# In-projection of a hybrid encoder layer: the other half of the tokens first, inputs laid out in long runs, diagonals moved, recurrent weights scaled ahead of the first tile

## The chip, the cores and the metric

One Trainium2 chip, eight cores. Each core holds one half (2,048 tokens, "own") of one of the four sequences and computes the layer's output for it. It also projects the other half of its sequence, because keys, values and the recurrence need all 4,096 tokens. The cores don't exchange anything. The metric is device microseconds of the slowest core, the median of the executions.

## The reference, cut to what matters

```
hn = rms_norm(h, mix_norm)
z = hn @ w_in                                  # 1024 -> 1792 columns
q, k, v, xr, xg = split(z, 512, 128, 128, 512, 512)
q = axial_rope(rms_norm(q per head)); k = axial_rope(rms_norm(k per head))
y_attn = softmax(q k^T / 8) v                  # bidirectional, 8 query heads, 2 key heads
xc = depthwise_conv4(xr) + conv_b              # centred
hr = rglru(xc, forward) + rglru(xc, backward)
y = concat(rms_norm(y_attn), rms_norm(hr * gelu(xg)))
h = h + y @ w_out
h = h + relu(rms_norm(h) @ w_up)^2 @ w_down
h = h + sigmoid(rms_norm(h) @ w_gate) * (p @ w_ple_proj)
out = rms_norm(h)
```

The other half of a sequence needs only k, v and xr: its q and xg are never used.

## The kernel before, in words

Everything is one program with an in-order instruction stream for each engine; semaphores order the engines. It has three stages: the in-projection, the recurrence (convolution, gates, scans), and the attention, beside which the output projection and the MLP of the own tokens run.

**In-projection.** Tokens go in 8 blocks of 512, each block in 4 tiles of 128 (t = 0 to 31). `own(blk)` says which blocks are own: 0 to 3. For each tile TensorE runs `qkv(t)`: 8 matmuls of 512 columns (q, own only) and 8 of 256 (k and v). For each block it runs `fm_group(blk, j, n)`, 8 matmuls of 512 columns that give 128 channels feature-major: j = 0 to 3 are xr (every block), j = 4 to 7 are xg (own only), so an own tile has two groups and another tile one. `qk_transpose(t)` turns the rotated q and k (5 small matmuls own, 1 otherwise). Once a block come `ssq(blk)`, 8 matmuls of ones on the squares of x for the RMS norm, and `cols(blk)`, which turns the result into columns. `ssq(blk + 1)` stands at the end of block blk.

**The other engines.** ScalarE squares (`part1`), copies V, takes roots, copies q and k out of PSUM (`part2`), and computes the squares of the next block (`squares`). In blocks whose successor is 5 to 7, GpSimd computes half of these squares, 4 in a row. VectorE does the norm sums, the scaling and half of the rotation, evicts every feature-major group (`fm_out`), and makes the rotation's tables for the next block (`tabs`). GpSimd rotates q and k of own tiles (`rotate`).

**Weights and inputs.** SyncE's queue loads the f32 input weights in 24 pieces of one row chunk each (`wsq` q, k and v; `wsf` xr; `wsg` xg), in rows of 2 or 3 KB, and the rotation tables in rows of 256 bytes. GpSimd's queue loads x, block by block, with a cast to bf16 on the way, in rows of 2 KB. ScalarE scales `wsq` by the norm's weight into `winq` and later `wsg` into one half of `winf`. VectorE scales `wsf` into the other half of `winf` after `part2(0)`. GpSimd issues x of block 1 only after these, and x of block 2 after tile 1.

**Around the end.** `diagonals(cc)` writes the weight matrices of the convolution (5 per chunk on VectorE and 5 on ScalarE) at tiles 24 to 31. The first `conv` on TensorE waits for all feature-major evictions. `gelu()` (4 instructions on ScalarE) runs after tile 30's copies. GpSimd issues 20 DMAs (`wbf<-wst`, the later weights cast to bf16 in DRAM) once its in-projection work is over.

Of the kernel before, what the change touches and what calls it, by code (L numbers as in the profile page):

```python
# [5 lines left out]
F32 = mybir.dt.float32  # L6
# [200 lines left out]
def build_program():  # L207
# [5 lines left out]
    xT_d = din("xT", [D, S_FULL])  # L213
    pT_d = din("pT", [256, TOK])
    w_in = din("w_in", [D, D_IN])
    ropeC = din("ropeC", [S_FULL, 64])
    ropeS = din("ropeS", [S_FULL, 64])
# [7 lines left out]
    w_in_v = w_in.rearrange("(c p) n -> p c n", p=128)  # L225
    xT_v = xT_d.rearrange("(c p) n -> p c n", p=128)
# [55 lines left out]
    tabC = [A2.take(f"tabC{i}", 256, F32) for i in range(2)]  # L282
    tabS = [A2.take(f"tabS{i}", 256, F32) for i in range(2)]

    A3 = Place(nc, g0, y0_at)
    wsq = [A3.take(f"wsq{c}", 768, F32) for c in range(8)]

    wsf = [T(nc, f"wsf{c}", 512, F32, r0 + c // 2 * 8256 + c % 2 * 2048) for c in range(8)]
    wsg = [T(nc, f"wsg{c}", 512, F32, r0 + c // 2 * 8256 + 4160 + c % 2 * 2048) for c in range(8)]
# [71 lines left out]
    def sem(name):  # L361
# [5 lines left out]
    d_wsq, d_wsf, d_wsg = ([sem(f"d_wsq{c}") for c in range(8)], [sem(f"d_wsf{c}") for c in range(8)],  # L367
                           [sem(f"d_wsg{c}") for c in range(8)])
# [28 lines left out]
    def own(blk):  # L397
        return blk < 4


    def fm_before(blk):
        return 8 * blk if blk <= 4 else 32 + 4 * (blk - 4)

    with nc.Block() as block:
# [3 lines left out]
        def _(e):  # L408
            def tabs(blk):
                sl, gl = blk % 2, blk * 512  # L410
                if blk >= 2:

                    e.wait_ge(s_tab, blk - 1)
                e.dma_start(out=tabC[sl].v(0, [[64, 4], [1, 64]]),
                            in_=ropeC[gl:gl + 512, :].rearrange("(t p) f -> p t f", p=128)).then_inc(d_tab[sl], 16)
                e.dma_start(out=tabS[sl].v(0, [[64, 4], [1, 64]]),
                            in_=ropeS[gl:gl + 512, :].rearrange("(t p) f -> p t f", p=128)).then_inc(d_tab[sl], 16)
# [3 lines left out]
            for c in range(8):  # L421
                if c == 3:

                    e.wait_ge(d_x0[0], 16)
                e.dma_start(out=wsq[c].full(), in_=w_in_v[:, c, 0:768]).then_inc(d_wsq[c], 16)
            tabs(0)
            for c in range(8):

                e.dma_start(out=wsf[c].full(), in_=w_in_v[:, c, 768:1280]).then_inc(d_wsf[c], 16)
            for c in range(8):  # L430
                e.dma_start(out=wsg[c].full(), in_=w_in_v[:, c, 1280:D_IN]).then_inc(d_wsg[c], 16)
            for blk in range(1, 8):
                tabs(blk)


            def x_load(tb):
                if tb >= 2:

                    e.wait_ge(d_out, 8 * 16 * (tb - 1))
                e.dma_start(out=H[tb % 2].v(0, [[512, 8], [1, 512]]),  # L440
                            in_=xT_v[:, :, tb * 512:(tb + 1) * 512]).then_inc(d_hx[tb % 2], 16)
# [31 lines left out]
        def _(e):  # L473
            q = Count(q_pool)

            def x_load(blk):
                e.dma_start(out=xT[blk % 3].v(0, [[512, 8], [1, 512]]),
                            in_=xT_v[:, :, blk * 512:(blk + 1) * 512]).then_inc(d_xT[blk % 3], 16)
# [4 lines left out]
            for half in range(2):  # L483
                e.dma_start(out=xT[0].v(2048 * half, [[512, 4], [1, 512]]),
                            in_=xT_v[:, 4 * half:4 * half + 4, 0:512]).then_inc(d_x0[half], 16)
# [12 lines left out]
            e.wait_ge(s_winf, 8)  # L498
            x_load(1)

# [8 lines left out]
            def rotate(t):  # L509
# [18 lines left out]
                e.wait_ge(s_cp, t + 1)  # L528
# [7 lines left out]
            for t in range(32):  # L536
                blk, i = t // 4, t % 4
                if 4 <= blk < 7 and i == 1:
                    squares(blk + 1)
                if own(blk):  # L540
                    rotate(t)
                if t == 1:
                    x_load(2)
                if t == 3:

# [121 lines left out]
        def _(e):  # L667
# [4 lines left out]
            def ssq(blk):  # L672

                e.wait_ge(s_sqx, blk + 1)
                if blk >= 5:
                    e.wait_ge(s_sqp, blk - 4)
# [24 lines left out]
            def fm_group(blk, j, n):  # L701
                if n == 0:
                    e.wait_ge(s_winf, 8)
                if n == 4:
                    e.wait_ge(s_wing, 8)
                if n >= 2:
                    e.wait_ge(s_fme, n - 1)
                for c in range(8):
                    i_ = mm(PS(4 + n % 2, 0, [[1, 512]]), winf.c(c * 1024 + j * 128, c * 1024 + (j + 1) * 128),
# [3 lines left out]
            def qkv(t):  # L713
# [11 lines left out]
                for c in range(8):  # L725
                    if t == 0:
                        e.wait_ge(s_winq, c + 1)
# [13 lines left out]
            for n in range(4):  # L741
                fm_group(0, n, n)
            qkv(2)
            qk_transpose(0)
            qkv(3)
            qk_transpose(1)
            for n in range(4, 8):
                if n == 7:
                    ssq(1)
                fm_group(0, n, n)  # L750
            for t in range(4, 32):
# [5 lines left out]
                if own(blk):  # L757
# [3 lines left out]
                else:  # L761
                    fm_group(blk, i, n + i)
                    qk_transpose(t - 2)
                if blk < 7 and i == 3:
                    ssq(blk + 1)
            qk_transpose(30)
# [166 lines left out]
            for s in STEPS:  # L933
# [9 lines left out]
                elif k == 2:  # L943
                    qk_transpose(31)
# [43 lines left out]
        def _(e):  # L988
# [21 lines left out]
            def squares(blk, half):  # L1010
# [7 lines left out]
                if half or blk >= 5:  # L1018
# [18 lines left out]
            def part1(t):  # L1037
# [10 lines left out]
                if 1 <= blk < 4 and i >= 2:  # L1048
                    squares(blk + 1, i - 2)
                elif 4 <= blk < 7 and i == 1:  # L1050
# [736 lines left out]
```

## Time and profile before

| | |
|---|---|
| median of 3 executions | 1415.72 us (1414.38 to 1415.86) |
| profiled execution | 1415.92 us, of which the span on its slowest core (3) is 1414.4 us |
| cores' spans | 1405.3 to 1414.4 us |
| TensorE busy | 1233.0 us, 87% |
| in-projection | first matmul 23.4 us, first convolution matmul 218.0 us |
| recurrence, up to the attention's first exponentials | about 218 to 387 us |
| attention and all that follows | about 387 us to the end |

A window row gives for one stretch its length, each engine's busy time with its number of instructions, the granted TensorE clock as a share of 2.4 GHz, the busy share of the 16 DMA engines, and what they moved in GB/s. A timeline row gives start, duration, engine, line, operation, output and inputs, count, and in brackets how long the engine had been idle and what released it.

### The profile page before, as it was taken

To read this page: it belongs to the slowest core of one execution; us is meant where nothing else is said; L and a number is where in the kernel's file an instruction comes from. 1 tells how busy PE (TensorE), PEld (TensorE's weight loads), DVE (VectorE), ACT (ScalarE), POOL (GpSimd) and SP (SyncE) were. 2 spreads that over 40 slices of the span, in tenths; PEclk is the share of its full clock that TensorE was granted. 3 is DMA by queue.
4 is the path that set the end of the run, shared out by engine and by line. 5 is a ranking of instruction groups with operands and counts; after the bars stand their busy time and mean duration, and the time that the engine had idled before them with its cause. 6 is when DMAs were issued, how large, how long until landed. Compare 5 with 4: busy or idle time off the path is not lost.

```text
span 1414.4 us, 35753 instructions; the slowest of 8 cores (1405.3 to 1414.4 us)
## 1 busy us (share of the span) xinstructions
PE 1233.0 (87%) x13688; PEld 520.0 (37%) x13688; DVE 610.4 (43%) x870; ACT 907.1 (64%) x1123; POOL 457.6 (32%) x456
## 2 busy tenths in 40 slices
PE   3799998577277779999998999999889999999996
PEld 1355553232022223444433344443333433444442
DVE  1668864889951212322215342221624321364226
ACT  4444567979899998656667766666777677230014
POOL 1445541121102204432123743221364321246312
PEclk9899999888599999999999999999999999999998
DMA  8722459999910061322231342522124242345441
GB/s 187 145 38 38 77 74 106 117 106 114 110 31 1 1 209 38 109 105 91 92 117 36 98 150 92 179 93 91 61 70 151 90 152 82 129 140 195 149 149 60
DMA packets 45235, 144.03 MB, mean 102 GB/s; under 512 B 13456, under 2 KB 22800, under 8 KB 34192
## 3 DMA queue, kind: packets, MB, share of 16 engines
q1 hardware_dynamic: 32480, 110.29, 22.8%
q0 software_dynamic: 12592, 31.46, 18.3%
q8 instruction: 115, 1.88, 0.5%
q14 instruction: 48, 0.39, 0.1%
HBM read 164.81 MB, written 29.36 MB: 137 GB/s over the span
## 4 chain that ended last, share of the span: by engine, by line
PE 69%; ACT 13%; issue 7%; DVE 7%; DMA 2%; POOL 1%; DVEq 0%; ACTq 0%; SPq 0%; POOLq 0%
PE ps L669 69%; ACT PT L992 7%; ACT la L992 2%; DMA xT<-xT 1%; ACT L999 1%; ACT lr L992 1%; DVE HF L1475 1%; DMA tabS<-ropeS 1%; DVE xc L1293 1%; DVE gz L1296 1%; DVE H L1296 1%; DVE gz L1290 0%; DVE li L1290 0%; POOL xcb L576 0%; DVE li L1296 0%
## 5 line engine op out<-in xcount | busy, mean ns | idle before, releaser
L992 ACT ACTIVATE PT<-ps,misc 128x1024 bf16<-128x1024 f32 x512 | 536.4, 1125 | 193.9 <-PE ps L669 193.8
L669 PE MATMUL ps<-hb,ring 128*32 128x512 bf16 (+1 forms) x3648 | 230.8, 386 | 7.7 <-DVE gz L1290 7.1
L669 PE MATMUL ps<-AT,ring 128*32 128x512 bf16 (+1 forms) x3040 | 233.3, 379 | 0.0
L669 PE MATMUL ps<-QT,KT 64*128 64x512 bf16 x1024 | 170.8, 389 | 65.7 <-ACT PT L992 60.4
L669 PE MATMUL ps<-PT,VX 128*32 128x512 bf16 x3072 | 217.6, 389 | 0.4
L481 POOL TENSOR_TENSOR AT<-rl 128x512 bf16<-128x512 f32 x128 | 137.9, 1079 | 182.2 <-DVE rl L1293 181.7
L1293 DVE TENSOR_SCALAR rl<-ps 128x512 f32<-128x512 f32 x128 | 88.3, 691 | 204.9 <-PE ps L669 201.7
L1290 DVE TENSOR_TENSOR gz<-ps,rr 128x512 f32<-128x512 f32 x64 | 44.2, 690 | 280.9 <-PE ps L669 278.4
L669 PEld LDWEIGHTS ps<-AT,ring 128*32 128x32 bf16 (+1 forms) x3040 | 106.4, 97 | 115.0 <-issue 1.7
L669 PEld LDWEIGHTS ps<-hb,ring 128*32 128x32 bf16 (+1 forms) x3648 | 103.9, 98 | 117.1 <-issue 18.5
L669 PEld LDWEIGHTS ps<-QT,KT 64*128 64x128 bf16 x1024 | 38.0, 94 | 196.8 <-issue 196.8
L669 PEld LDWEIGHTS ps<-PT,VX 128*32 128x32 bf16 x3072 | 61.2, 96 | 123.2 <-issue 94.4
L669 PE MATMUL ps<-xT,winf 128*128 128x512 bf16 x384 | 95.3, 395 | 10.5 <-DVE winf L1293 6.0
L481 POOL TENSOR_TENSOR sqn<-H 128x512 f32<-128x512 f32 x49 | 50.9, 1039 | 158.1 <-DVE H L1290 131.0
L669 PE MATMUL ps<-XR,dg 128*128 128x512 bf16 x320 | 75.1, 395 | 6.6 <-ACT la L992 6.3
L992 ACT ACTIVATE hbl<-H,prm 128x512 bf16<-128x512 f32 x16 | 11.4, 721 | 106.2 <-DVE H L1290 106.2
L669 PE MATMUL ps<-hbl,ring 128*128 128x512 bf16 x320 | 70.5, 379 | 0.0
L669 PE MATMUL ps<-xcb,wbd 128*128 128x512 bf16 x96 | 32.1, 473 | 40.8 <-POOL xcb L576 23.7
L576 POOL CAST xcb<-xc 128x1024 bf16<-128x1024 f32 x16 | 27.2, 1700 | 124.5 <-DVE xc L1293 108.4
L481 POOL TENSOR_TENSOR ysq<-y 128x512 bf16<-128x512 f32 x16 | 16.6, 1039 | 157.1 <-DVE y L1290 157.1
L669 PE MATMUL ps<-winq,xT 128*128 128x256 bf16 (+1 forms) x384 | 62.7, 314 | 0.0
L669 PEld LDWEIGHTS ps<-xT,winf 128*128 128x128 bf16 x384 | 37.5, 101 | 51.7 <-issue 17.4
(136 smaller groups left out, 1440.6 us busy)
## 6 DMA issues: line engine op xcount, KB each, us to landing
ring<-wbf SPq DMA_DIRECT2D x80, 1024.0 KB, 4.8
wbf<-wst POOLq DMA_DIRECT2D x20, 1024.0 KB, 103.0
H<-xT SPq DMA_DIRECT2D x4, 2048.0 KB, 12.6
xT<-xT POOLq DMA_DIRECT2D x7, 1024.0 KB, 9.0
out<-H SPq DMA_DIRECT2D x24, 256.0 KB, 6.9
wsq<-w_in SPq DMA_DIRECT2D x8, 384.0 KB, 8.6
wsf<-w_in SPq DMA_DIRECT2D x8, 256.0 KB, 9.0
wsg<-w_in SPq DMA_DIRECT2D x8, 256.0 KB, 9.6
```

The costliest lines, as they stand in the source:

```text
L481: return e.tensor_tensor(out=out, in0=in_, in1=in_, op=ALU.mult)
L576: e.tensor_copy(out=xcb[n % 4].full(), in_=xc[n % 4].full()).then_inc(s_xcb, 1)
L669: return e.matmul(out, lhsT=lhsT, rhs=rhs, start=start, stop=stop)
L992: return e.activation(out=out, in_=in_, func=func, **kw)
L999: e.preload_act_table_set(TABLES[names[0]])
L1290: return e.tensor_tensor(out=out, in0=in0, in1=in1, op=op)
L1293: return e.tensor_scalar(out=out, in0=in0, scalar1=s1, scalar2=None, op0=op0)
L1296: return e.scalar_tensor_tensor(out=out, in0=in0, scalar=scalar, in1=in1, op0=op0, op1=op1)
L1475: e.tensor_tensor_scan(out=o_, data0=a_, data1=u_, initial=init, op0=ALU.mult, op1=ALU.add).then_inc(s_scan, 1)
```

## The change

- The other half comes first: `own(blk)` is now blk >= 4. Blocks 0 to 3 are the other tokens, blocks 4 to 7 the own ones. `first_token` maps a block to its tokens.
- x, the weights and the rotation tables are laid out by the host so that a partition reads one run: x 16 KB (8 KB for each half of the first block), weights 4 KB in 14 pieces, both tables together 2 KB.
- Of the weights, only k and v (1 MB) are loaded ahead of block 0, then xr. q and xg follow behind x of block 1, and ScalarE scales them in blocks 2 and 3, two pieces a tile.
- VectorE scales the xr weights ahead of the first tile: 6 pieces before `part1(0)`, 2 behind it. x of blocks 1 and 2 is issued as soon as half of the xr weights landed.
- GpSimd computes half of the squares for blocks 1 to 4 instead of 5 to 7.
- The last block is now an own one: its xg groups follow behind tile 31. Both last copies come ahead of `gelu()`, which waits for all 48 evictions.
- VectorE's diagonals 1 to 3 move out of tiles 27 to 31, in between the first convolutions.
- The own x of the residual is loaded in 16 KB runs too.

```diff
-        return blk < 4
+        return blk >= 4
+    def first_token(blk):
+        return (blk + 4) % 8 * 512
     def fm_before(blk):
-        return 8 * blk if blk <= 4 else 32 + 4 * (blk - 4)
+        return 4 * blk if blk <= 4 else 16 + 8 * (blk - 4)
...
+            for k in range(2):
+                e.dma_start(out=wsk.c(k * 1024, k * 1024 + 1024), in_=w_kv[:, k * 1024:k * 1024 + 1024]).then_inc(d_wsk[k], 16)
             tabs(0)
+            e.wait_ge(d_x0[0], 16)
+            for k in range(4):
+                e.dma_start(out=wsf[k].full(), in_=w_xr[:, k * 1024:k * 1024 + 1024]).then_inc(d_wsf[k], 16)
+            tabs(1)
+            e.wait_ge(d_xT[1], 16)
+            tabs(2)
+            for k in range(4):
+                e.dma_start(out=wsq.c(k * 1024, k * 1024 + 1024), in_=w_q[:, k * 1024:k * 1024 + 1024]).then_inc(d_wsq[k], 16)
+            tabs(3)
+            for k in range(4):
+                e.dma_start(out=wsg[k].full(), in_=w_xg[:, k * 1024:k * 1024 + 1024]).then_inc(d_wsg[k], 16)
...
             def x_load(blk):
-                e.dma_start(out=xT[blk % 3].v(0, [[512, 8], [1, 512]]),
-                            in_=xT_v[:, :, blk * 512:(blk + 1) * 512]).then_inc(d_xT[blk % 3], 16)
+                r = first_token(blk) // 4
+                e.dma_start(out=xT[blk % 3].full(), in_=xT_d[r:r + 128, :]).then_inc(d_xT[blk % 3], 16)
...
-            e.wait_ge(s_winf, 8)
+            e.wait_ge(d_wsf[1], 16)
             x_load(1)
+            x_load(2)
...
-                if 4 <= blk < 7 and i == 1:
+                if blk < 4 and i == 1:
                     squares(blk + 1)
...
-            for n in range(4):
-                fm_group(0, n, n)
-            qkv(2)
...
+            fm_group(0, 0, 0)
+            for t in range(2, 32):
...
+            for j in range(4, 8):
+                if j == 6:
+                    qk_transpose(30)
+                fm_group(7, j, fm_before(7) + j)
+            qk_transpose(31)
...
-                if t == 1:
-
-                    for c in range(8):
-                        e.wait_ge(d_wsg[c], 16)
-                        act(winf.c(c * 1024 + 512, c * 1024 + 1024), wsg[c].full(), AF.Copy,
+                if blk == 2:
+                    for c in (2 * i, 2 * i + 1):
+                        e.wait_ge(d_wsq[c // 2], 16)
+                        act(winq.c(c * 768, c * 768 + 512), wsq.c(c * 512, c * 512 + 512), AF.Copy,
+                            scale=prm.c(P_MIX + c, P_MIX + c + 1)).then_inc(s_winq, 1)
+                if blk == 3:
+                    for c in (2 * i, 2 * i + 1):
+                        e.wait_ge(d_wsg[c // 2], 16)
+                        act(winf.c(c * 1024 + 512, c * 1024 + 1024), wsg[c // 2].c(c % 2 * 512, c % 2 * 512 + 512), AF.Copy,
                             scale=prm.c(P_MIX + c, P_MIX + c + 1)).then_inc(s_wing, 1)
...
+            part2(31)
             gelu()
-            part2(31)
...
+            def recurrent_weights(c):
+
+                e.wait_ge(d_wsf[c // 2], 16)
+                ts(winf.c(c * 1024, c * 1024 + 512), wsf[c // 2].c(c % 2 * 512, c % 2 * 512 + 512), prm.c(P_MIX + c, P_MIX + c + 1), ALU.mult).then_inc(s_winf, 1)
+
             tabs(0)
+            for c in range(6):
+                recurrent_weights(c)
             part1(0)
+            recurrent_weights(6)
+            recurrent_weights(7)
             part2(0)
...
             conv(0)
+            diagonals(1)
             conv(1)
+            diagonals(2)
+            diagonals(3)
             conv(2)
```

## Rows read from the trace of the kernel before

**Rows 1.** The page's busy times (busy, share of the span, instructions).

```profile
PE 1233.0 (87%) x13688; PEld 520.0 (37%) x13688; DVE 610.4 (43%) x870; ACT 907.1 (64%) x1123; POOL 457.6 (32%) x456
```

**Rows 2.** Windows by block: all before block 1, then blocks 1, 4, 5, 6, 7.

```profile
23.00:72.30 49.30, 37.96 (x162) 17.23 (x163) 24.02 (x47) 25.48 (x51) 16.84 (x26) 0.86 0.79 175
...
72.30:100.40 28.10, 28.10 (x165) 15.32 (x164) 20.44 (x32) 12.03 (x32) 12.51 (x13) 1.00 0.25 41
...
156.70:173.30 16.60, 13.99 (x84) 8.33 (x83) 14.15 (x26) 9.41 (x30) 8.72 (x9) 0.90 0.45 69
173.30:188.60 15.30, 15.22 (x94) 8.99 (x93) 8.93 (x27) 8.26 (x29) 5.97 (x6) 1.00 0.52 87
188.60:203.50 14.90, 14.13 (x85) 8.08 (x84) 10.94 (x31) 10.41 (x36) 4.41 (x5) 1.00 0.37 36
203.50:217.60 14.10, 11.94 (x77) 7.35 (x76) 10.50 (x36) 9.64 (x37) 10.58 (x21) 1.00 0.93 113
```

**Rows 3.** Timeline of the start, up to the first feature-major group.

```profile
17.94 2.19 ACT L992 ACTIVATE sqx<-xT 128x512 bf16<-128x512 bf16 x4 [8.64 <-DMA xT<-xT]
21.08 2.19 ACT L992 ACTIVATE sqx<-xT 128x512 bf16<-128x512 bf16 x4 [0.95 <-DMA xT<-xT]
...
23.17 6.82 ACT L992 ACTIVATE winq<-wsq,prm 128x768 bf16<-128x768 f32 x8
...
23.41 3.57 PE L669 MATMUL ps<-sqx,ones 128*128 128x512 bf16 x8 [23.41 <-ACT sqx L992]
...
36.95 3.25 DVE L1293 TENSOR_SCALAR winf<-wsf,prm 128x512 bf16<-128x512 f32 x8
...
40.35 4.85 PE L669 MATMUL ps<-xT,winf 128*128 128x512 bf16 x11 [6.01 <-DVE winf L1293]
```

**Rows 4.** One wait of TensorE, 0 to 430 us (total, times, longest).

```profile
PE ps L669 <- DVE GX L1290: 4.5, 1, 4.5
```

**Rows 5.** Windows with weight loads alone, then with one x load alone.

```profile
36.00:40.75 4.75, 0.40 (x2) 0.15 (x3) 4.61 (x12) 0.00 (x0) 0.00 (x0) 0.83 1.01 356
...
87.00:91.00 4.00, 4.00 (x27) 2.27 (x26) 3.20 (x6) 2.02 (x4) 2.99 (x4) 1.00 1.20 195
```

**Rows 6.** DMA issues between 30 and 75 us: x of blocks 1, 2 (KB, us to landing).

```profile
xT<-xT POOLq DMA_DIRECT2D x2, 1024.0 KB, 12.2
```

**Rows 7.** Timeline of block 4, where GpSimd squares beside VectorE.

```profile
161.94 4.79 DVE L1290 TENSOR_TENSOR sq<-qn,GCk 128x128 f32<-128x128 f32 x1 [0.17 <-DVE qn L1290]
162.54 4.03 POOL L481 TENSOR_TENSOR sqx<-xT 128x512 bf16<-128x512 bf16 x4
...
166.65 0.28 DVE L1290 TENSOR_TENSOR t<-qn,GSk 128x128 f32<-128x128 f32 x1
...
169.00 0.27 PE L699 MATMUL ps<-identb,qr 128*128 128x128 bf16 x1 [2.54 <-ACT KT L992]
```

**Rows 8.** The xg weights' scaling on ScalarE (ns min/median/max, first and last start).

```profile
L992 ACT ACTIVATE winf<-wsg,prm x8: 705/706/707, 41.6 to 45.9; 128x512 bf16<-128x512 f32 x8
```

**Rows 9.** Timeline of TensorE at a block's end and at the in-projection's end.

```profile
186.92 1.89 PE L669 MATMUL ps<-sqx,ones 128*128 128x512 bf16 x8
188.65 1.04 PE L669 MATMUL ps<-winq,xT 128*128 128x256 bf16 x8
...
217.60 0.22 PE L699 MATMUL ps<-identb,qr 128*128 128x128 bf16 x1 [1.83 <-ACT KT L992]
218.04 8.81 PE L669 MATMUL ps<-XR,dg 128*128 128x512 bf16 x40 [0.23 <-issue]
```

**Rows 10.** Timeline of GpSimd and ScalarE behind the in-projection.

```profile
204.46 9.96 POOL L566 DMA_DIRECT2D wbf<-wst  x20
...
219.50 7.31 ACT L992 ACTIVATE GX<-GX 128x2048 bf16<-128x2048 bf16 x4
...
224.06 1.04 POOL L576 CAST xcb<-xc 128x1024 bf16<-128x1024 f32 x1 [9.63 <-DVE xc L1293]
...
231.76 1.11 ACT L992 ACTIVATE la<-ps,misc 128x1024 f32<-128x1024 f32 x1 [4.48 <-PE ps L669]
```

More of the change, by code:

```diff
@@ L674, in ssq @@
                 e.wait_ge(s_sqx, blk + 1)
[L675 to L676 removed]
+                if 1 <= blk <= 4:
+                    e.wait_ge(s_sqp, blk)
                 if blk:
@@ L756, in _ @@
                     cols(blk)
-                if own(blk):
+                if own(blk) and blk < 7:
                     fm_group(blk, 2 * i, n + 2 * i)
@@ L1096, in _ @@
                 part1(t)
-                if t == 1:
-                    for c in range(8):
-                        e.wait_ge(d_wsg[c], 16)
-                        act(winf.c(c * 1024 + 512, c * 1024 + 1024), wsg[c].full(), AF.Copy,
+                if blk == 2:
[7 more added lines that the diff above has]
+                        act(winf.c(c * 1024 + 512, c * 1024 + 1024), wsg[c // 2].c(c % 2 * 512, c % 2 * 512 + 512), AF.Copy,
                             scale=prm.c(P_MIX + c, P_MIX + c + 1)).then_inc(s_wing, 1)
-                if blk == 0 and i >= 2:
-                    part2(t - 2)
-                    squares(1, i - 2)
+                if t == 3:
+                    part2(1)
+                    squares(1, 0)
                 if blk < 7 and i == 3:
                     logs(blk + 1)
-                if t >= 4:
+                if t >= 2 and t != 3:
                     part2(t - 2)
@@ L1418, in _ @@
                 part1(t)
-                if own(blk):
+                if own(blk) and blk < 7:
                     fm_out(blk, 2 * i, n + 2 * i)
+                elif blk:
+                    fm_out(blk, i, n + i)
                 else:
-                    fm_out(blk, i, n + i)
+                    fm_out(0, i - 1, i - 1)
                 part2(t)
-                if own(blk):
+                if own(blk) and blk < 7:
                     fm_out(blk, 2 * i + 1, n + 2 * i + 1)
+                elif t == 3:
+                    fm_out(0, 3, 3)
                 if i == 2 and blk < 7:
                     tabs(blk + 1)
-                if t >= 25 and t % 2:
-                    diagonals((t - 25) // 2)
+                if t == 25:
+                    diagonals(0)
+            for j in range(4, 8):
+                fm_out(7, j, fm_before(7) + j)
             def conv(n):
@@ L1688, in prep_inputs @@
     cols = np.concatenate([qcols, kcols, np.arange(640, D_IN)])
-    w_in_p = np.ascontiguousarray(w_in[:, cols])
+    w_in_p = w_in[:, cols].reshape(8, 128, D_IN).transpose(1, 0, 2)
+    part = lambda lo, hi: np.ascontiguousarray(w_in_p[:, :, lo:hi].reshape(128, 8 * (hi - lo)))
     gqp, gqs = _perm_sai(f(inp["q_norm"])[0])
```

133 lines of the change are left out of this document (54 added, 79 removed).

## The prediction, made before the changed kernel ran

> **What bounds the kernel now.** I read the page first: TensorE is busy 87% of the span [rows 1], but that is a mean over three stages. The change touches only the first stage, so I read the in-projection by windows of one block each [rows 2], then the timeline of its start [rows 3], the waits [rows 4], the DMA [rows 5, 6] and its end [rows 9, 10].
>
> The reader is to see three things. First, an own block is pure TensorE work: block 1 takes 28.10 us with TensorE busy all of it, and blocks 2 and 3 repeat it. VectorE has 20 to 23 us of work in it and ScalarE 12 to 14, so both fit under it. Second, the blocks of the other half are shorter and not as full: 16.60, 15.30, 14.90 and 14.10 us for 4, 5, 6 and 7. Third, the part before block 1 is poor: 49.30 us with 37.96 busy and the clock at 0.86 of 2.4 GHz, after 23.4 us in which TensorE does nothing [rows 2, 3]. An own block should cost 28.1, so the start loses some 20 us beyond the load of x. It waits 6.01 us for the xr weights, whose scaling VectorE starts only at 36.95 [rows 3], and 4.5 us for evictions that wait for the xg weights [rows 4]. After each wait its matmuls run at 1.2 GHz: the 11 behind the first wait take 4.85 us.
>
> The sum is made on the profiled execution (1415.92 us, span 1414.4). The median of the runs is 1415.72, 0.2 us below it.
>
> **Part 1, until x is there (0 us).** Both halves of x of block 0 are needed for the first ssq. Their squares start at 17.94 and 21.08, and ssq at 23.41 [rows 3]. Do long runs bring them earlier? The window with one x load alone moves 195 GB/s as written in bf16, which is 390 GB/s read in f32, from 2 KB rows; weights alone come at 356 GB/s, also from 2 KB rows [rows 5]. So both kinds seem bound by bytes, not by the length of a row. The bytes ahead are about as many as before: x 2.1 MB read, and on the other queue 1.5 MB (k and v weights 1.05, tables 0.26, constants 0.18) where there were 1.3 (three q, k, v pieces and the constants). I take 0. The bounds: 4 us earlier, if rows of 8 KB let the 3.6 MB come at rows 5's 356 GB/s with little ramp, and 1 us later by the added 0.2 MB.
> The Trainium skill ("DMA: Bandwidth & Descriptors", section "Why small descriptors are slow") gives a fixed overhead of about 3 cycles for a packet, 27% at 256 bytes; by that, 2 KB rows (64 beats) already lose only 4 to 5%, so x would gain 0.3 us, and only the rotation tables gain much. Rows 5 agree with the first.
>
> **Part 2, block 0 (20 us, where there were 49).** From 23.4: ssq 3.4 us at the low clock; qkv(0) only k and v, 8 matmuls of 256 columns at 0.21 us (half of the 0.43 that each of the 8 ssq matmuls of 512 takes in 3.4 us [rows 3]), 1.7; the norm's logarithm hides in it; cols 1.0; qkv(1) 0.9. That is 30.4. The k and v scaling on ScalarE is a third of 6.82 us of columns plus its fixed part, about 3.4, done before TensorE asks. The xr weights (2.1 MB) are issued at 17.9, behind the first half of x, and at 350 GB/s are there by 26; six of eight scalings (3.25 us for 8, so 0.41 each [rows 3]) are then done, and the last two wait behind part1(0), to 31.7. The first group ends at 32. The rest of the block is 3 groups of 1.73 (8 ones-matmuls start to start, 186.92 to 188.65 [rows 9]), two qkv of 0.87, transposes, and ssq 1.73: 9 us. It must also wait for x of block 1: issued at 22.5, when half the xr weights landed; the x loads beside other traffic took 12.2 us [rows 6], so 34 to 35, and then 4.03 us of GpSimd's squares [rows 7] to 39. With the chain of small operations and VectorE held up by these squares (next part) I put 3 us on top: block 1 starts at 44. Bounds 40 and 50.
>
> **Part 3, other blocks 1 to 3 (50 us).** The nearest rows are blocks 4 to 6, which have the same matmuls, GpSimd's squares included: 16.60, 15.30, 14.90, mean 15.6 [rows 2]. To ScalarE the change adds in blocks 2 and 3 8 scalings each, 8 x 0.63 = 5.0 us (8 from 41.6 to 45.9 start, 0.71 each alone [rows 8]), on 8.3 to 10.4 us of its own in a block of 15 [rows 2]. It fits, but tightly, as the chain of each tile passes ScalarE four times: 1.5 us for each of the two. The sum is 46.8 + 3.0 = 49.8, so block 4 starts at 93.8. The squares of block 2 stand inside `part1(5)` and hold ScalarE until x of block 2 landed: issued at 23.5 it lands by 43 to 47, squares needed at 47. That just fits. Bounds: 13.4 a block (qkv 3.5, groups 6.9, ssq and cols 2.7, transposes 0.3), and 18 a block.
> Why not 13.4? In block 4 a VectorE operation of 128x128 took 4.79 us, where the next of its kind took 0.28, while GpSimd squared for 4.03 us, and TensorE then stood 2.54 us [rows 7] with the clock at 0.90 over the block [rows 2]. This now happens up to four times instead of three.
> The Trainium skill ("SBUF — State Buffer", section "Who interferes with whom") says that a VectorE instruction with two SBUF inputs contends with a GpSimd instruction that reads SBUF, each locking the other out. The trace agrees with 4.79 against 0.28 us. If the rule strikes every block as it did block 4 (16.6 us), blocks 1 to 3 take 49.8 before the scaling in place of 46.8, and the sum is 3 us later: a step towards rival B.
>
> **Part 4, own blocks (112 us).** Blocks 4, 5, 6 at 28.1: 84.3. Block 7 has no ssq behind it: 28.1 - 1.73 = 26.4. Then the first convolution waits for the last eviction, 0.69 and a latency, 1.1; before it waited 1.83 us for a key copy [rows 9]. Sum 111.8. VectorE's first diagonals (1.07 us) fall in an own tile where it is busy 23.4 of 28.2 us: hidden. The q and xg weights must be there by 93: x of blocks 2 to 4 and the two weights are 10.9 MB with tables, 31 us at 350 GB/s, from 34 to 65. Covered by 28 us.
>
> **Part 5, behind it (0 us).** The diagonals between convolutions take 1.07 and 2.14 us of a VectorE that there waits 3 us for TensorE. If that cover were gone they would cost 2 us at most. `gelu` starts with the first convolution as before; its 7.31 us end 4.5 us before the gates [rows 10]. GpSimd's 20 weight DMAs, 9.96 us to issue, used to be over before the first convolution; now they follow rotate(31), about 3 us before it, and the first cast `xcb` comes at +8 instead of +6 us. The gates need it at +13 [rows 9, 10]: hidden by some 4 us; without this cover 2 us. Everything later shifts as it stands.
>
> **Sum.** New first convolution: 23.4 + 20.6 + 49.8 + 111.8 = 205.6 us; before 218.0 [rows 9]. Gain 12.4 us: 1415.9 - 12.4 = 1403.5, and 1403.3 against the median. I say 1403.
>
> **Rivals.**
> *A, the long runs speed the start.* x of block 0 lands 4 us earlier and x of the next blocks too, so blocks 1 to 3 lose their waits and take 15.5 us with the scaling: another 4 + 3 x 1.1 = 7.3 us, 1396. For it: only 3.4 MB came in the first 18 us, far below 356 GB/s, so something but bytes costs there. Against: 2 KB rows reach the full rate later [rows 5].
> *B, the first half is starved.* x loads, weights and doubled ScalarE work come in the shortest blocks; each wait drops the clock. Blocks 1 to 3 take 18 and block 0 24: 3 x 1.4 + 3.4 = 8 us given back, 1411. For it: rows 6 and 7.
> *C, slower.* One mechanism: blocks 0 to 3 run at 1.2 GHz throughout, because the tile's chain over ScalarE (scaling included) and VectorE leaves a gap in every tile. The 13.4 us of matmuls then take 26 a block, blocks 1 to 3 take 78 instead of 50: 28 lost, 12 gained, 1431; at 22 us a block it is 1419. It decides at an average other block of 16.6 + 12.4/3 = 20.7 us. Against: blocks 5 and 6 with the same chain hold clock 1.00 [rows 2].
> *D, no change:* the start's saving is eaten whole, 1415.
>
> **How the numbers follow.** A tells by its own price, B by its own. Forecast (1397 to 1408): 0.55. A (below 1397): 0.17. B (1408 to 1413): 0.15. D 0.05. C 0.08. Less than 0.2% (2.8 us) is about what a measurement of this kernel can't tell from no change. Faster 0.87, same 0.05, slower 0.08. The range 1391 to 1411 leaves out a few in 100 below and D, C and a piece of B above.
>
> **What would show each step.** The first ssq at 23 us (part 1), earlier by A. The first `xT,winf` matmul at 30 instead of 40 us; block 1 at 44; block 4 at 94 with a mean of 16.6 us a block and clock near 0.95; own blocks at 28.1; the first convolution at 206, and the first exponentials 12 us earlier than 387. I am wrong if ScalarE or DMA waits fill blocks 1 to 3, if own blocks exceed 28.1 because of x, or if the stage behind grows through GpSimd's later casts.

## The result, and the profile after

| | before | after |
|---|---|---|
| median of the runs | 1415.94 us | 1399.99 us (1398.43 to 1402.51) |
| ratio after / before | | 0.9877 [0.9839, 0.9916] |
| profiled execution, its slowest core | 1415.92 us, core 3, span 1414.4 us | 1402.51 us, core 6, span 1401.0 us |
| first ssq, first xr group, first convolution matmul, on that core | 23.41, 40.35, 218.04 us | 22.06, 28.41, 203.73 us |
| first exponentials | 387.16 us | 372.55 us |

The kernel is 1.2% faster. In some executions of any kernel here the cores of one die show a lower granted clock and the time is longer: such runs of the kernel before, at 1432 to 1434 us, stay in the ratios of e3 to e6 and e8 to e11 below, shift them by 0.2 to 0.4% and widen them, and the profiled executions of e7 and e11 are such too, so medians and starts are compared there.

Between the slowest cores of the two profiled executions the gain is made ahead of the first convolution: 14.3 us there, 14.6 at the first exponentials, and 13.4 at the end of the span. They are different cores, though. In the mean of all eight the first convolution comes 11.9 us earlier (214.3 before, 202.4 after), the first matmul of queries and keys 13.4 (372.4 and 358.9), and the end of the span 14.2 (1410.2 and 1396.0). So most of the gain lies ahead of the convolution, and 1 to 2 us come in the recurrence; their cause was not looked for. The page's busy times hardly moved against [rows 1], so the gain is idle time that went away, not work:

```profile
span 1401.0 us, 35725 instructions; the slowest of 8 cores (1390.2 to 1401.0 us)
...
PE 1226.5 (88%) x13643; PEld 518.1 (37%) x13688; DVE 615.1 (44%) x870; ACT 906.0 (65%) x1127; POOL 460.2 (33%) x460
```

The windows by block answer to [rows 2], with the order of the blocks reversed. The columns are those of [rows 2]; the first window is all of block 0, then come the other blocks 1, 2, 3 and the own blocks 4 to 7.

```profile
22.00:46.49 24.49, 18.42 (x89) 9.49 (x91) 14.84 (x34) 10.76 (x34) 5.81 (x7) 0.93 1.00 215
46.49:59.93 13.44, 13.23 (x83) 8.15 (x84) 7.26 (x22) 7.88 (x27) 4.62 (x5) 1.00 0.98 267
59.93:75.06 15.13, 13.84 (x83) 8.08 (x84) 10.86 (x28) 12.06 (x36) 4.76 (x5) 1.00 0.55 118
75.06:89.56 14.50, 13.82 (x83) 8.09 (x84) 9.44 (x27) 11.94 (x37) 4.09 (x4) 1.00 0.44 92
89.56:117.26 27.70, 27.43 (x155) 14.87 (x157) 20.74 (x36) 13.80 (x36) 12.46 (x21) 1.00 0.26 51
117.26:145.40 28.14, 27.88 (x163) 15.31 (x165) 23.48 (x36) 13.95 (x36) 15.96 (x17) 1.00 0.22 45
145.40:173.54 28.14, 27.93 (x162) 15.32 (x165) 25.27 (x41) 16.84 (x46) 16.60 (x17) 1.00 0.20 20
173.54:203.73 30.19, 27.14 (x164) 15.10 (x166) 24.60 (x37) 15.05 (x45) 22.87 (x28) 1.00 0.04 7
```

The blocks of the other half are now nearly full: 13.44, 15.13 and 14.50 us at clock 1.00, where [rows 2] have 16.60 us at 0.90 for the first of them. Two blocks are worse than forecast: block 0 (24.49 us with 18.42 busy) and the last (30.19 with 27.14 busy). TensorE's matmuls have three kinds of waits above 0.5 us in all up to 215 us (total, times, longest), and the first kind counts the 22.06 us before the first ssq as well:

```profile
PE ps L667 <- ACT sqx L989: 28.0, 2, 22.1
...
PE ps L667 <- DVE GX L1291: 2.9, 2, 1.8
...
PE ps L697 <- ACT KT L989: 1.5, 2, 1.1
```

The waits of [rows 3] and [rows 4] for weights are gone. A new one stands at the end of block 0. First TensorE's timeline there, to be read beside [rows 3], then VectorE's, ScalarE's and GpSimd's:

```profile
22.06 3.57 PE L667 MATMUL ps<-sqx,ones 128*128 128x512 bf16 x8 [22.06 <-ACT sqx L989]
...
28.41 1.89 PE L667 MATMUL ps<-xT,winf 128*128 128x512 bf16 x8
...
35.54 1.89 PE L667 MATMUL ps<-xT,winf 128*128 128x512 bf16 x8
43.39 3.05 PE L667 MATMUL ps<-sqx,ones 128*128 128x512 bf16 x7 [5.96 <-ACT sqx L989]
```

```profile
35.06 1.08 DVE L1291 TENSOR_TENSOR sq<-qn,GCk 128x128 f32<-128x128 f32 x1 [0.17 <-DVE qn L1291]
36.06 1.12 DVE L1291 TENSOR_TENSOR t<-qn,GSk 128x128 f32<-128x128 f32 x1
37.29 0.94 DVE L1291 TENSOR_TENSOR qr<-sq,t 128x128 bf16<-128x128 f32 x1
38.15 1.26 DVE L1291 TENSOR_TENSOR GCk<-tab,gq 128x256 f32<-128x256 f32 x1
39.33 0.41 DVE L1291 TENSOR_TENSOR GSk<-tab,gq 128x256 f32<-128x256 f32 x1
39.67 0.27 DVE L1339 TENSOR_REDUCE sst<-sq 128x2 f32<-128x128 f32 x1
```

```profile
40.03 0.29 ACT L989 ACTIVATE sst<-sst,colE 128x2 f32<-128x2 f32 x1 [4.95 <-DVE sst L1339]
...
40.69 2.17 ACT L989 ACTIVATE sqx<-xT 128x512 bf16<-128x512 bf16 x4
```

```profile
34.95 4.17 POOL L480 TENSOR_TENSOR sqx<-xT 128x512 bf16<-128x512 bf16 x4 [9.38 <-DMA xT<-xT]
```

x of block 1 is there at 34.95, when GpSimd starts its half of the squares. Beside it VectorE's operations of 128x128 take 0.94 to 1.12 us instead of some 0.3 [rows 7], so its sum `sst` for tile 3 comes at 39.67. ScalarE's half of the squares is queued in order behind the root of that sum: it starts at 40.69, though its input was there 5.7 us earlier. TensorE idles 5.96 us and then runs ssq at the low level of its clock: 3.05 us for the first 7 matmuls and 3.27 for all 8, where 8 take 1.89 in [rows 9].

The end of the last block answers to [rows 9, 10]. This is the timeline of four engines:

```profile
197.97 1.27 DVE L1291 TENSOR_TENSOR GX<-ps,sb 128x512 bf16<-128x512 f32 x2
...
198.79 3.61 PE L667 MATMUL ps<-xT,winf 128*128 128x512 bf16 x15 [1.85 <-DVE GX L1291]
...
200.47 9.89 POOL L564 DMA_DIRECT2D wbf<-wst  x20
...
203.73 8.60 PE L667 MATMUL ps<-XR,dg 128*128 128x512 bf16 x38 [1.05 <-DVE GX L1291]
204.85 7.31 ACT L989 ACTIVATE GX<-GX 128x2048 bf16<-128x2048 bf16 x4
```

The convolution waits for the last eviction as forecast (1.05 us). The other wait, 1.85 us, wasn't forecast: VectorE evicts the xg groups only when it is through with tile 31's normalising and rotation. GpSimd's 20 weight DMAs start 3.3 us before the convolution, and TensorE doesn't lose by it: from the first convolution matmul to the first one of queries and keys it is 158.1 us before and 157.8 after on these cores, 158.1 and 156.6 in the mean of eight.

### The profile page after: what moved, and what is told of

It reads as the page before. It is cut to its first block, busy times and chain, and to the rows that moved or that the text cites. A ratio compares the mean times of both kernels' runs of the same rounds, so it can differ in the third digit from the quotient of the medians.

```text
span 1401.0 us, 35725 instructions; the slowest of 8 cores (1390.2 to 1401.0 us)
## 1 busy us (share of the span) xinstructions
PE 1226.5 (88%) x13643; PEld 518.1 (37%) x13688; DVE 615.1 (44%) x870; ACT 906.0 (65%) x1127; POOL 460.2 (33%) x460
## 3 DMA queue, kind: packets, MB, share of 16 engines
q0 software_dynamic: 5552, 31.46, 17.8%
## 4 chain that ended last, share of the span: by engine, by line
PE 72%; ACT 14%; issue 7%; DVE 5%; DMA 1%; POOL 1%; ACTq 0%; DVEq 0%; POOLq 0%
PE ps L667 71%; ACT PT L989 7%; ACT la L989 2%; ACT lr L989 1%; ACT L996 1%; DMA xT<-xT 1%; DVE HF L1482 1%; DVE gz L1297 1%; DVE H L1297 1%; DVE xc L1294 0%; ACT sqx L989 0%; DVE gz L1291 0%; POOL xcb L574 0%; DVE yan L1297 0%; DVE fgh L1291 0%
## 5 line engine op out<-in xcount | busy, mean ns | idle before, releaser
L667 PE MATMUL ps<-xT,winf 128*128 128x512 bf16 x373 | 88.4, 379 | 2.7 <-DVE GX L1291 1.8
L667 PE MATMUL ps<-xcb,wbd 128*128 128x512 bf16 x96 | 33.6, 494 | 41.2 <-POOL xcb L574 23.1
L574 POOL CAST xcb<-xc 128x1024 bf16<-128x1024 f32 x16 | 27.5, 1721 | 113.7 <-DVE xc L1294 110.2
L612 POOL TENSOR_TENSOR sumh<-sumh,sqn 128x512 f32<-128x512 f32 x42 | 54.1, 1287 | 6.0
## 6 DMA issues: line engine op xcount, KB each, us to landing
wsq<-w_q SPq DMA_DIRECT2D x4, 512.0 KB, 17.8
```

The source lines that it names most:

```text
L574: e.tensor_copy(out=xcb[n % 4].full(), in_=xc[n % 4].full()).then_inc(s_xcb, 1)
L612: q.on(e.tensor_tensor(out=sum_h.full(), in0=sum_h.full(), in1=sq_n[d % 2].full(), op=ALU.add))
L667: return e.matmul(out, lhsT=lhsT, rhs=rhs, start=start, stop=stop)
```

## The experiments

Every kernel is the changed one with one edit, unless said. Its ratio is to the kernel before on the same chip: e3 to e6, e8 and e9 ran on one chip, the others from c0 on on another. Where the intervals are wide, I read the starts on all eight cores of the profiled execution, as their mean:

| kernel | ratio | median us | first ssq | ssq of block 1 | first convolution |
|---|---|---|---|---|---|
| before | 1 | 1415.94 | 22.2 | 64.8 | 214.3 |
| changed | 0.9877 [0.9839, 0.9916] | 1399.99 | 20.6 | 41.7 | 202.4 |
| c0, changed again | 0.9889 [0.9874, 0.9904] | 1400.62 | 21.1 | 41.1 | 202.1 |
| e1, x in short runs | 0.9932 [0.9920, 0.9945] | 1405.69 | 21.9 | 43.2 | 205.9 |
| e2, q weights first | 0.9921 [0.9909, 0.9934] | 1403.96 | 21.0 | 47.1 | 206.7 |
| e3, squares early | 0.9830 [0.9768, 0.9891] | 1396.63 | 20.4 | 37.5 | 196.4 |
| e4, ScalarE squares | 0.9830 [0.9769, 0.9891] | 1397.21 | 20.4 | 38.2 | 197.9 |
| e5, diagonals in tiles | 0.9905 [0.9869, 0.9940] | 1405.66 | 20.4 | 41.1 | 209.1 |
| e6, weights scaled late | 0.9871 [0.9804, 0.9937] | 1400.67 | 20.5 | 44.3 | 204.5 |
| e7, before with long x | 0.9984 [0.9974, 0.9993] | 1413.56 | 20.8 | 64.6 | |
| e8, eviction early | 0.9845 [0.9784, 0.9905] | 1398.89 | 20.2 | 40.6 | 200.7 |
| e9, e3 and e8 | 0.9817 [0.9749, 0.9885] | 1394.87 | 20.6 | 37.8 | 196.1 |
| e10, all in short runs | 0.9874 [0.9812, 0.9935] | 1401.19 | 23.4 | 43.6 | 204.1 |
| e11, before with moved diagonals | 1.0010 [0.9942, 1.0077] | 1432.35 | 22.0 | 65.0 | 213.6, six cores |

For "before", e7 and e11 the ssq of block 1 stands behind an own block 0, so that column compares the other kernels alone. e7's first convolution is left out: its cores ran at a granted clock of 0.92 to 0.95.

One more measure is sharper than the means. When x comes differs from core to core, and with it every start. But from the ssq of block 4, at the end of block 3, to the first convolution each of the 64 profiled cores of the changed kernel, c0, e1 to e4, e6 and e10 takes 115.9 us (115.89 to 115.94). So what an edit of the start costs or gains is all there at the ssq of block 4, and what an edit of the end does is read from this stretch alone: e8 and e9 take 115.2 (115.13 to 115.18), e5 takes 123.1 (122.7 to 124.3).

**c0, the changed kernel again, as the reference.**

> The changed kernel again, as the control of the runs beside it. The theory (the first half's order lets the in-projection end 12 us earlier, everything behind it shifts) expects 0.988 to 0.991 of before, and a first convolution matmul at 199 to 205 us on every core, where before had 212 to 218.

It gave 0.9889 [0.9874, 0.9904], and first convolutions at 200.5 to 205.9 us, one core later than expected. e1, e2 and e7 ran beside it on the same chip, so their medians are compared with its 1400.62.

**e1: x in rows of 2 KB, as before; the weights stay in long runs.** The own x of the residual, read much later, goes back to 2 KB rows with it.

```diff
-                r = first_token(blk) // 4
-                e.dma_start(out=xT[blk % 3].full(), in_=xT_d[r:r + 128, :])
+                r = first_token(blk)
+                e.dma_start(out=xT[blk % 3].v(0, [[512, 8], [1, 512]]), in_=xT_v[:, :, r:r + 512])
```

> The changed kernel with x in DRAM as before, so that x loads read rows of 2 KB. Theory (loads are bound by bytes): the first ones-matmul within 1 us of the changed kernel's 22.1, x of block 1 lands within 1 us of 34.9, total within 0.2% of the changed kernel. Rival (long runs carry part of the gain): the first ones-matmul 2 us later or more, and a total 3 to 6 us above the changed kernel.

It is 5.1 us slower than c0, 3.8 of them in the mean first convolution; the rest was not traced, and the residual's x may have part in it. The theory that only bytes count fell. The DMA issues between 34 and 50 us show how; first the changed kernel's, then e1's (KB, us to landing):

```profile
wsq<-w_q SPq DMA_DIRECT2D x4, 512.0 KB, 17.8
...
xT<-xT POOLq DMA_DIRECT2D x1, 1024.0 KB, 16.3
```

```profile
wsq<-w_q SPq DMA_DIRECT2D x4, 512.0 KB, 10.7
...
xT<-xT POOLq DMA_DIRECT2D x1, 1024.0 KB, 26.0
```

With short rows this x, that of block 3, lands 10 us later (means of eight cores 15.0 and 25.4), and these weights on the other queue land 7 us earlier (means 17.3 of the six cores that issue them in that time, and 13.3 of eight). The two queues' packets and MB between 20 and 34 us, q0 x's and q1 the weights', first the changed kernel's, then e1's, show much the same bytes (3.10 and 2.91 MB) shared out otherwise:

```profile
q0 software_dynamic: 155, 1.16, 56.6%
q1 hardware_dynamic: 610, 1.94, 42.1%
```

```profile
q1 hardware_dynamic: 720, 2.36, 59.4%
q0 software_dynamic: 538, 0.55, 37.8%
```

Where nothing else loads (from 101 us on), x takes 8.7 us in long runs and 8.6 in short ones. So short rows cost nothing by themselves; beside another load they cost the queue that has them part of its share. e1's TensorE waits at the start of block 1, and once more in block 2, where GpSimd and ScalarE stand still for x of block 3 (ScalarE 2.67 us); each time it has the low clock behind it:

```profile
45.83 3.57 PE L668 MATMUL ps<-sqx,ones 128*128 128x512 bf16 x8 [7.17 <-POOL sqx L481]
...
71.60 4.03 POOL L481 TENSOR_TENSOR sqx<-xT 128x512 bf16<-128x512 bf16 x4 [8.13 <-DMA xT<-xT]
...
75.98 0.26 PE L698 MATMUL ps<-identb,qr 128*128 128x128 bf16 x1 [3.17 <-ACT KT L990]
77.88 3.62 PE L668 MATMUL ps<-xT,winf 128*128 128x512 bf16 x8
```

The first wait is in the changed kernel too (5.96 us); the second is e1's own.

The Trainium skill ("DMA: Bandwidth & Descriptors", section "Queues, rings and completion order") says that each engine takes packets in turn from the queues that it serves. From that rule I infer that a queue whose turns carry more bytes gets more of them; the direction of the trace, 0.55 against 1.16 MB for x, agrees.

**e2: q's weights loaded and scaled ahead of xr's, as before.**

```diff
             for k in range(4):
+                e.dma_start(out=wsq.c(k * 1024, k * 1024 + 1024), in_=w_q[:, k * 1024:k * 1024 + 1024]).then_inc(d_wsq[k], 16)
+            for k in range(4):
                 e.dma_start(out=wsf[k].full(), in_=w_xr[:, k * 1024:k * 1024 + 1024]).then_inc(d_wsf[k], 16)
```

(ScalarE's eight scalings of q's weights move from block 2 to ahead of block 0 with them.)

> The changed kernel, but the q weights (2 MB) are loaded ahead of the xr weights and scaled ahead of block 0, not in block 2. Theory (the order pays by what it needs late): 2 MB more in front of x of block 1 at 0.34 MB per us put it 6 us later, ScalarE's 8 scalings add 5 us ahead of the first norm; block 2 comes 0 to 1.5 us shorter; in all 5 to 8 us above the changed kernel. Rival (the start is bound by block 0's chain and not by bytes): within 2 us of it.

It is 3.3 us slower than c0, between the theory's 5 to 8 and the rival's 2. The mean first xr group goes from c0's 27.6 to 32.9 us, the first convolution from 202.1 to 206.7. So leaving q's weights out of the start is worth 3 to 5 us, the smaller part of the gain. The larger part can't be undone by itself: the other half coming first is what allows it, and with an own block at the start q's weights are needed there. That wasn't tried.

**e7: the kernel before, with x alone in long runs.**

> The kernel before with nothing changed but x in DRAM, in runs of 8 and 16 KB. Theory (bytes): within 0.2% of before (0.998 to 1.002), first ones-matmul between 22 and 24 us. Rival (long runs carry part of the gain): 0.996 or less.

It gained 2.4 us over the kernel before (0.9984 [0.9974, 0.9993]): inside the theory's 0.2%, less than the rival wanted, and more than nothing. The mean first ssq comes at 20.8 us instead of 22.2, 1.4 us earlier, where the changed kernel's comes 1.5 and c0's 1.1 us earlier.

**e3: ScalarE's half of the squares of block 1 ahead of the wait.** They are issued inside `part1(3)`, behind the last small square, instead of behind `part2(1)`:

```diff
+                elif t == 3:
+                    squares(1, 0)
...
                 if t == 3:
                     part2(1)
-                    squares(1, 0)
```

> The changed kernel, but ScalarE's four squares for block 1 stand right behind tile 3's own square, ahead of its wait for VectorE. Theory (block 1 starts late because ScalarE's squares are queued behind sums that VectorE, held up by GpSimd's squares, delivers at 39.9 us): the ones-matmuls of block 1 start when GpSimd's squares end, at 39 to 40 us instead of 43.4, and the total falls by 3 to 5 us. Rival (x of block 1 or the clock bounds it): they start at 42 us or later, total within 1 us.

The median is 1396.63 us, 3.4 less than the changed kernel's; the mean ssq of block 1 comes 4.2 us earlier and the first convolution 5.9. The difference of the two is mostly the clock: the 8 ssq matmuls take 1.89 us on all eight cores, and 3.27 to 3.57 on seven of the changed kernel's. ScalarE squares as soon as x lands, and TensorE waits 1.33 us for GpSimd and keeps its clock. These are ScalarE, then TensorE:

```profile
34.82 2.19 ACT L989 ACTIVATE sqx<-xT 128x512 bf16<-128x512 bf16 x4
...
38.87 1.89 PE L667 MATMUL ps<-sqx,ones 128*128 128x512 bf16 x8 [1.33 <-POOL sqx L480]
```

**e4: ScalarE does all eight squares of block 1, GpSimd none.**

```diff
-                if blk < 4 and i == 1:
+                if 1 <= blk < 4 and i == 1:
                     squares(blk + 1)
...
+                elif t == 3:
+                    squares(1, 0)
+                    squares(1, 1)
```

> As the early squares, but ScalarE takes all eight squares for block 1 and GpSimd none, so nothing of GpSimd reads beside VectorE in block 0. Theory (the lock between GpSimd's squares and VectorE's two-input operations): VectorE's operations of tile 2 at 35 us take 0.3 us each instead of about 1, and the ones-matmuls start about 0.5 us after the early-squares kernel's, as ScalarE needs 4.4 us for eight; total within 1 us of that kernel. Rival (VectorE was slow for another reason): its operations at 35 us stay at 1 us.

As fast as e3 (1397.21 us). It tells the lock from the queue. With no GpSimd beside them VectorE's operations of the same tile take 0.29 us, where they take 1.08 and 1.12 in the changed kernel:

```profile
34.49 0.29 DVE L1293 TENSOR_TENSOR sq<-qn,GCk 128x128 f32<-128x128 f32 x1 [0.17 <-DVE qn L1293]
34.70 0.29 DVE L1293 TENSOR_TENSOR t<-qn,GSk 128x128 f32<-128x128 f32 x1
...
35.97 0.28 DVE L1341 TENSOR_REDUCE sst<-sq 128x2 f32<-128x128 f32 x1
```

But e3 keeps the lock (its VectorE operations take 1.13 and 0.94 us) and is as good, so the lock alone was not the loss. It became one through ScalarE's queue, in which the squares stood behind a small root that VectorE's sum held up. The lock isn't shown to be free: without it the sum comes at 35.97 instead of 39.67, but e4 also doubles ScalarE's squares, which puts the mean ssq of block 1 0.7 us behind e3's. The lock gone and the old order of ScalarE kept was not run; by that sum I estimate that it would have let the squares start some 3.7 us earlier too.

**e8: the first xg eviction of tile 31 before tile 31's rotation on VectorE.**

```diff
+                if t == 31:
+                    fm_out(7, 4, fm_before(7) + 4)
                 part2(t)
...
-            for j in range(4, 8):
+            for j in range(5, 8):
                 fm_out(7, j, fm_before(7) + j)
```

> The changed kernel, but VectorE evicts the first xg group of the last block ahead of the second part of tile 31, not behind it. Theory (TensorE waits 1.85 us there because its PSUM bank is emptied behind 3.2 us of tile 31's work): that wait goes, the last key transpose comes a little later, and the total falls by 1 to 2 us. Rival (the chain of tile 31 is the bound): no difference, or 0.7 us later.

1398.89 us, 1.1 less than the changed kernel and 1.7 less than c0. The mean convolution comes 1.6 us earlier, but 1.1 of it stands already at the ssq of block 1, which this edit can't touch. The edit's own gain is that of the last stretch: 115.2 us on every core instead of 115.9, some 0.75 us, less than the 1 to 2 expected. TensorE's only wait for an eviction before the convolution's own is now

```profile
198.88 1.89 PE L667 MATMUL ps<-xT,winf 128*128 128x512 bf16 x8 [1.10 <-DVE GX L1291]
```

instead of 1.85.

**e9: e3 and e8 together.**

> Early squares and early eviction together. Theory: the gains add, 4 to 6 us below the changed kernel, 0.984 to 0.987 of before. Rival (what block 0 gains, blocks 2 and 3 give back waiting for ScalarE's scalings or for x): less than 2 us.

1394.87 us, 0.9817 [0.9749, 0.9885]: the lowest median, 5 us below the changed kernel. The profiled mean of the convolution is 196.1, little below e3's 196.4; the last stretch is as short as e8's.

**e5: the diagonals back in tiles 27, 29 and 31.**

```diff
-                if t == 25:
-                    diagonals(0)
+                if t >= 25 and t % 2:
+                    diagonals((t - 25) // 2)
...
             conv(0)
-            diagonals(1)
             conv(1)
-            diagonals(2)
-            diagonals(3)
```

> The changed kernel with VectorE's diagonals 1 to 3 back in tiles 27, 29 and 31. Theory (VectorE is covered by TensorE in own tiles, but not at the very end): the two inner ones cost nothing, the one at tile 31 puts 1.07 us in front of the evictions that TensorE waits for; 0 to 1.5 us above the changed kernel. Rival (own tiles have no room): 3 us or more above it.

5.7 us slower than the changed kernel (1405.66 us over 12 runs, from 1403.7 to 1406.9), and the rival held. The last stretch, 123.1 us instead of 115.9, has it all: 7.2 us. First e5's VectorE, then its TensorE, in block 7:

```profile
201.83 2.28 DVE L1294 TENSOR_SCALAR dg<-identf,misc 128x128 bf16<-128x128 f32 x5
204.03 1.27 DVE L1291 TENSOR_TENSOR GX<-ps,sb 128x512 bf16<-128x512 f32 x2
```

```profile
198.55 1.89 PE L667 MATMUL ps<-xT,winf 128*128 128x512 bf16 x8 [1.99 <-DVE XR L1291]
...
204.86 1.87 PE L667 MATMUL ps<-xT,winf 128*128 128x512 bf16 x4 [4.14 <-DVE GX L1291]
```

Five diagonals take 2.28 us beside GpSimd's rotation, where they took 1.07 in the kernel before, whose last block has no rotation on GpSimd. They stand ahead of the evictions for which TensorE waits, 4.14 us now.

**e11: the kernel before, with the diagonals moved between the convolutions.**

> The kernel before with VectorE's diagonals 1 to 3 in between the first convolutions and nothing else. Theory (the diagonals cost 5 us in the changed order only because its last block is an own one, where VectorE sets the pace; the blocks of the other half leave it room): within 0.15% of before. Rival (they cost in either order): 0.998 or less.

1.0010 [0.9942, 1.0077], inconclusive within 0.7%. The spans of single cores tell more. Over all cores with a granted clock above 0.95 the mean span is 1407.9 us (64 spans), and 1410.2 for the kernel before beside it (118): 2.2 us less, at the edge of the theory's 0.15%. Cores 0, 1, 4, 5, 6 and 7 of its profile (granted clock 0.958 to 0.961) start the convolution at 213.6 us in the mean, and the same cores of the kernel before at 213.8; from the last ssq on, the stretch is some 0.65 us shorter, as TensorE's last wait for a key copy falls from the 1.83 us of [rows 9] to 0.80 and one of 0.61 for an eviction follows.

So the move gains in either order: about 2 us with the last block one of the other half, of which the traces show 0.65 ahead of the convolution, and 6 to 7 us with an own one.

**e6: VectorE scales the xr weights behind `part2(0)` again.**

```diff
-            for c in range(6):
-                recurrent_weights(c)
             part1(0)
-            recurrent_weights(6)
-            recurrent_weights(7)
             part2(0)
+            for c in range(8):
+                recurrent_weights(c)
```

> The changed kernel with all eight scalings of the xr weights behind the second part of tile 0, as before. Theory: the first xr group starts at about 31 to 34 us instead of 28.4, but block 1 waits for x and its squares until 43.4 anyway, 7.9 us after the last group of block 0; the delay is swallowed, total within 1 us. Rival (block 0's chain is on the path): 3 us above it.

The median is close to that of the changed kernel (1400.67 against 1399.99), and yet TensorE waits for the weights and loses its clock (first xr group, 8 matmuls in 3.45 us):

```profile
29.15 3.45 PE L667 MATMUL ps<-xT,winf 128*128 128x512 bf16 x8 [2.61 <-DVE winf L1294]
...
43.68 2.97 PE L667 MATMUL ps<-sqx,ones 128*128 128x512 bf16 x8 [2.85 <-ACT sqx L989]
```

The second wait shrinks from 5.96 to 2.85 us, but that isn't time had back. In the mean the first xr group comes 2.6 us later than the changed kernel's (29.9 against 27.3), the ssq of block 1 also 2.6 (44.3 against 41.7), and the convolution 2.2. So the delay isn't swallowed, against the theory: block 1 hangs on block 0's chain as well as on x. The median shows less, 0.7 us; the interval of 0.6% either way holds 2 us.

**e10: all inputs in short rows, the order as changed.**

> The changed kernel with both sides in short rows: x in rows of 2 KB, the k and v weights in rows of 1 KB and the other weights in rows of 2 KB. Theory (two queues share the DMA engines by pieces, so x in 2 KB rows loses to weights in 4 KB rows): with equal rows x of blocks 1 and 2 takes 11 to 14 us to land instead of 18 in the short-x kernel and 13 in the changed one, and half or more of the loss comes back, 0.989 to 0.992 of before. Rival (short rows are slow in themselves): x takes 18 us or more again and the total is that of the short-x kernel, 0.993, or above.

1401.19 us, against e1's 1405.69 on the same chip: with both queues in short rows most of e1's loss isn't seen in the median, as the sharing theory wants. In the starts half of it is: the mean first convolution, 204.1, lies midway between c0's 202.1 and e1's 205.9. The landings are mixed too: between 34 and 50 us x takes 21.1 us, between the 16.3 of the changed kernel and e1's 26.0 (means of eight cores 20.6, 15.0 and 25.4), and x of blocks 1 and 2 takes 13.5 and 23.1 where I expected 11 to 14. The weights w_q don't go back to the changed kernel's landing: 13.5 us in the mean, as in e1.

```profile
wsq<-w_q SPq DMA_DIRECT2D x4, 512.0 KB, 15.1
...
xT<-xT POOLq DMA_DIRECT2D x1, 1024.0 KB, 21.1
```

And the mean first ssq is the latest of all, 23.4 us. So sharing explains the direction for x's queue and about half of the size; what the rest is stays open.

## Why the prediction was right or wrong, step by step

The median came 3 us below the forecast and the likeliest case was the right one. On the profiled execution the forecast was 1403.5 us and 1402.5 came. But that closeness is in part luck: its terms were off by -1.3, +3.8, -6.7 and +2.4 us, and the slowest core of this execution gained less than the mean one behind the convolution.

| term of the sum | forecast us | measured us |
|---|---|---|
| Part 1, until the first ssq | 23.4 | 22.06 |
| Part 2, block 0 | 20.6 | 24.43 |
| Part 3, blocks 1 to 3 | 49.8 | 43.07 |
| Part 4, own blocks and the last eviction | 111.8 | 114.17 |
| first convolution | 205.6 | 203.73 |
| Part 5, behind it | 0 | -0.3 to the attention, +0.9 over all |

**Part 1** missed by a small amount: I took 0 for the long runs, as both loads seemed bound by bytes. The first ssq comes 1.5 us earlier in the mean of the cores, and e7 shows that x's runs alone bring 1.4. Within the bound of 4.

**Part 2** failed in its last sentence. The list of small pieces held: the first xr group started at 28.4 us and ended at 30.3, where I had 30 and 32. Its end was mis-sized: I put 3 us on top for VectorE held up by the squares and took the next ssq at the full clock, 1.73 us; it came at 43.39 and took 3.1. I did not ask what is queued behind the held-up sum. It was ScalarE's half of the very squares for which the next block waits. e3 shows this: moving four instructions up takes 3.4 us off the median and 5.9 off the mean first convolution. e4 shows that the lock exists (0.29 against 1.1 us); e3 shows that most of its harm goes with the order of ScalarE's work alone.

**Part 3** was mis-sized the other way: 15.6 us a block, by blocks 4 to 6 of before, plus 1.5 for each scaling. The lower bound of 13.4 was reached by block 1. Two things failed. The lock that cost 2.54 us [rows 7] depends on what VectorE does just then: in block 1 GpSimd squares from 46.81 to 50.84, and VectorE has a single small sum in that time and starts the rest at 50.52. And ScalarE's added 5 us fitted: 12.06 us busy in 15.13, with one wait of 1.09 us on `KT` in blocks 2 and 3 together beyond half a microsecond. Rival C, the low clock in all these blocks, is refuted by clock 1.00 in each. Rival B's starvation is not seen either in the changed kernel, but e1 shows a part of it: with short runs of x it comes, at 5 us. That is also what my 0 for the long runs missed: x of block 1 landed at 34.95, where I had 34 to 35, but in e1 GpSimd's squares, which wait for it, start at 37.2 us in the mean of the cores instead of 33.1 (c0 34.1). The bytes argument of rival A's "against" is thereby wrong in part: x alone isn't faster in long runs, x beside weights is.

**Part 4** missed by 2.4 us: the own block's 28.1 held for two blocks and was 27.70 for the first, but block 7 took 30.19 where I had 27.5. I costed TensorE's last groups and the last eviction, and not that VectorE, with 24.6 us of work in that block and its operations drawn out by GpSimd's rotation, is the one that sets the pace at the end. e8 takes 0.75 us of it back.

**The diagonals:** the working asked only what they cost in their new place, and nothing there shows a cost, as forecast. What their move gains it put at nothing, without a reason. e11 shows about 2 us in the kernel before, and e5 shows that left in the tiles they would have cost 5.7 us of the median once the last block is an own one. **The late casts and weight DMAs** of GpSimd were hidden, as forecast: the first cast `xcb` comes 6.5 us after the first convolution matmul instead of 6.0, not 8. Not forecast is that in the mean of eight cores the stretch from the convolution to the attention is 1.5 us shorter.

What stays open: how much of the gain the other half alone brings. e2 gives 3 to 5 us to q's weights, e1 4 to 5 us to the long runs of x, e6 about 2 us of the starts to the early scaling, e5 6 to 7 us to the diagonals. Put into the kernel before, the long x and the moved diagonals bring some 2 us each (e7, e11). These aren't additive, and the swap of the halves itself wasn't undone: that the new order is what makes the start shorter is argued from the windows, not shown by a run. The 1 to 2 us gained in the recurrence are open too.

## What to carry to other kernels

When an input is late, ask which in-order queue holds its consumer, and behind what: an instruction whose data is there belongs ahead of one that waits for a slowed engine. When two queues load at the same time, row length decides part of who gets the bytes (0.55 or 1.16 MB for x here), so try the longest rows on the one on which the start depends. And a block's steady price doesn't hold for the last one, where the engine that was hidden sets the end.

## What the runs showed of the hardware that was not expected

- Row length changes the landing of x beside another queue (16.3 us in long rows against 26.0), and its neighbour's in the other direction (17.8 against 10.7), and doesn't change it alone (8.7 against 8.6). With both queues in short rows x takes 21.1.
- A VectorE operation of two f32 inputs of 128x128 takes 0.29 us alone and 0.94 to 1.13 beside GpSimd's squares; in [rows 7] one of them took 4.79. The Trainium skill ("SBUF — State Buffer", section "Who interferes with whom") says that a VectorE instruction with two SBUF inputs contends with a GpSimd instruction that reads SBUF; e4 agrees, with 0.29 us once GpSimd has no squares there. Also TENSOR_SCALAR with one SBUF input from f32 was drawn out beside GpSimd's rotation: 2.28 us for five diagonals instead of 1.07.
- The length of TensorE's wait ahead of the ssq of block 1 doesn't by itself tell the level of its clock behind it. After 5.96 us it was at the low level of its clock, after 1.33 us (e3) it was not. After 2.42 us (e4, core 3) the 8 matmuls took 3.51 us, so it was; after 2.83 us (changed kernel, core 7) and 3.60 us (c0, core 5) they took 1.89, so it was not.
- Behind the ssq of block 4 nothing varies: 64 cores of eight profiles take 115.89 to 115.94 us to the first convolution, though they come to that ssq at quite different times (means 80.5 us in e3, 90.8 in e2).
